# SSD heads in two bursts of four over five in-place slots, and the last LayerNorm by pairs of tiles with four pairs centred on GpSimd

**Profile.** How to read it: one execution, slowest core, us unless ns; L and a number is a source line. 1 busy time by engine, 2 the same in 40 slices (tenths; PEclk the granted TensorE clock), 3 DMA queues, 4 the chain that set the end, 5 groups by cost and what they waited for, 6 DMA issues and landing times.

```text
span 2134.8 us, 47746 instructions
## 1 busy us (share of the span) xinstructions
PE 2114.7 (99%) x17432; PEld 2090.7 (98%) x17432; DVE 1476.1 (69%) x2374; ACT 1140.3 (53%) x1687; POOL 157.1 (7%) x294
## 2 busy tenths in 40 slices
PE   9999999999999999999999999999999999999996
PEld 8999999999999999999999999999999999999996
DVE  8788877888698988544445776976666666444445
ACT  6666566665555554434344455666656665433333
POOL 1000000000002333000000010001111110000000
PEclk9999999999999999999999999999999999999998
DMA  7555555455557998555556575468888887555552
GB/s 283 188 174 173 190 186 173 163 180 189 189 188 226 310 299 280 178 177 180 182 178 207 177 272 204 160 229 279 280 287 283 274 287 244 177 186 178 178 179 99
DMA packets 125362, 451.78 MB, mean 212 GB/s; under 512 B 16056, under 2 KB 16312, under 8 KB 124232
## 3 DMA queue, kind: packets, MB, share of 16 engines
q1 hardware_dynamic: 101232, 366.41, 50.6%
q0 software_dynamic: 24048, 84.20, 12.8%
HBM read 427.87 MB, written 23.99 MB: 212 GB/s over the span
## 4 chain that ended last, share of the span: by engine, by line
PE 96%; DVE 2%; ACT 1%; DMA 1%; issue 0%; ACTq 0%; POOL 0%; DVEq 0%; SPq 0%
PE G L385 26%; PE G L386 26%; PE G L387 26%; PE M L385 4%; PE M L386 4%; PE M L387 4%; PE M L495 1%; DVE sb_wlo L1382 1%; PE M L505 1%; DMA sb_raw<-in_wstream 0%; DVE sb_resid L1666 0%; ACT sb_whi L856 0%; PE M L496 0%; PE M L480 0%; ACT sb_resid L1109 0%
## 5 line engine op out<-in xcount | busy, mean ns | idle before, releaser
L1382 DVE TENSOR_TENSOR sb_wlo<-sb_raw,sb_whi 128x1024 fp32r<-128x1024 f32 x688 | 836.0, 1223 | 585.7 <-ACT sb_whi L856 584.9
L856 ACT ACTIVATE sb_whi<-sb_raw 128x1024 fp32r<-128x1024 f32 x688 | 722.6, 1057 | 738.5 <-PE G L387 614.7
L385 PE MATMUL G<-sb_xH,sb_whi 128*128 128x264 f32 (+1 forms) x3072 | 876.8, 285 | 1.2 <-DVE sb_wlo L1382 0.7
L387 PE MATMUL G<-sb_xH,sb_wlo 128*128 128x264 f32 (+1 forms) x3072 | 872.6, 284 | 0.0
L386 PE MATMUL G<-sb_xL,sb_whi 128*128 128x264 f32 (+1 forms) x3072 | 872.2, 284 | 0.0
L385 PEld LDWEIGHTS G<-sb_xH,sb_whi 128*128 128x128 f32 x3072 | 578.9, 188 | 7.9 <-issue 4.8
L386 PEld LDWEIGHTS G<-sb_xL,sb_whi 128*128 128x128 f32 x3072 | 578.7, 188 | 0.0
L387 PEld LDWEIGHTS G<-sb_xH,sb_wlo 128*128 128x128 f32 x3072 | 578.5, 188 | 0.0
L386 PE MATMUL G<-sb_hL,sb_whi 128*128 128x264 f32 x704 | 200.2, 284 | 0.0
L387 PE MATMUL G<-sb_hH,sb_wlo 128*128 128x264 f32 x704 | 199.8, 284 | 0.0
L385 PE MATMUL G<-sb_hH,sb_whi 128*128 128x264 f32 x704 | 199.3, 283 | 0.0
(11 more groups left out here) (366 smaller groups left out, 2964.2 us busy)
## 6 DMA issues: line engine op xcount, KB each, us to landing
sb_raw<-in_wstream SPq DMA_DIRECT2D x688, 512.0 KB, 3.9
sb_st<-in_state_ssd POOLq DMA_DIRECT2D x32, 512.0 KB, 6.1
out_new_ssd_s<-sb_st POOLq DMA_DIRECT2D x32, 512.0 KB, 4.0
sb_tmp<-in_state_ssd POOLq DMA_DIRECT2D x34, 256.0 KB, 5.0
sb_cumbc<-scr_cum POOLq DMA_DIRECT2D x8, 1024.0 KB, 5.0
sb_resid<-in_state_ssd POOLq DMA_DIRECT2D x30, 256.0 KB, 4.4
sb_kc<-in_kc POOLq DMA_DIRECT2D x8, 512.0 KB, 8.3
sb_vc<-in_vc POOLq DMA_DIRECT2D x8, 512.0 KB, 5.8
```

The source lines that it names most:

```text
L385: pe.matmul(out, w, kH, start=start, stop=False)
L387: return pe.matmul(out, wlo[:, slot, col:col + P], kH, start=False, stop=stop)
L856: act.activation(whi[:, slot, :], raw[:, slot, :], ACT.Copy).then_inc(hi_ready, 1)
L1382: dve.tensor_tensor(wlo[:, slot, :], raw[:, slot, :], whi[:, slot, :].bitcast(F32), ALU.subtract)\
```

**Old kernel.**

- median time: 2136.77 us (2135.85 to 2136.92, three runs)
- the profiled execution: its time, its span: 2136.4 us, 2134.8 us
- TensorE busy: 2114.7 us, 99%
- VectorE busy: 1476.1 us, 69%
- ScalarE busy: 1140.3 us, 53%
- GpSimd busy: 157.1 us, 7%
- chain that ended last, TensorE's share: 96%

**Task.**

```python
def step(state, inp):                     # one chunk of 128 tokens
    xdt_k, dA_k, b_k, c_k = inp
    cum = jnp.cumsum(dA_k, axis=1)
    seg = cum[:, :, None] - cum[:, None, :]
    decay = jnp.where(causal, jnp.exp(jnp.where(causal, seg, 0.0)), 0.0)
    cb = jnp.einsum('blgn,bsgn->blsg', c_k, b_k)
    y_diag = jnp.einsum('blsg,blsgh,bsghp->blghp', cb, decay, xdt_k)
    ...

def layer_norm(x, g, b):
    mu = jnp.mean(x, axis=-1, keepdims=True)
    var = jnp.mean(jnp.square(x - mu), axis=-1, keepdims=True)
    return (x - mu) * lax.rsqrt(var + LN_EPS) * g + b

f = swiglu(x, lp['w_ffn_gate'], lp['w_ffn_up'], lp['w_ffn_down'])
x = layer_norm(ALPHA * x + f, lp['ln_ffn_g'], lp['ln_ffn_b'])   # last step
```

**Modification.** E and MM become one tensor EM with five slots; the exponential and the mask product are written in place. TensorE takes the heads in two bursts of four, behind the sixth and the eighth unit of the z block, each pair with both first matmuls before both second ones; VectorE and ScalarE prepare heads 0 to 1, 2 to 4 and 5 to 7 in turn. In the last norm the sums of tile 14 are added on VectorE ahead of TensorE's sums, the variance comes before the first centring, the norm goes by pairs of tiles with its total and its reciprocal read from PSUM, and GpSimd subtracts the mean of pairs 2 to 5.

```diff
@@ -79,6 +79,7 @@
 U_F1 = (FT // 2) * 8
 U_F2 = 8 * (FT // 4)
 N_MISC = 3
+HEAD_SLOTS = 5
 N_FIRST = 3
 WARM_UP = 14
 LN = ("mix", "mem", "ffn")
...
@@ -253,10 +254,10 @@
         YB = 2 * YT * T * 4
         yH, yL = overlay(0, yH=([P, YT, T], F32R), yL=([P, YT, T], F32R))
-        (zs, cumbc, xdt, BT, CTt, cbm, cmask, E, MM, Btok, bcs, R, cacc, dttok, ncum, wtok, dts, chist) = overlay(
+        (zs, cumbc, xdt, BT, CTt, cbm, cmask, EM, Btok, bcs, R, cacc, dttok, ncum, wtok, dts, chist) = overlay(
             YB, zs=([P, XPG, T],), cumbc=([P, HPG, SEQ],), xdt=([P, 2, HPG * 64],),
-            BT=([P, T],), CTt=([P, T],), cbm=([P, 384],), cmask=([P, 384],), E=([P, 2, 384],),
-            MM=([P, 3, 384],), Btok=([P, 2, P],), bcs=([NSAMP, 2 * P],),
+            BT=([P, T],), CTt=([P, T],), cbm=([P, 384],), cmask=([P, 384],), EM=([P, HEAD_SLOTS, 384],),
+            Btok=([P, 2, P],), bcs=([NSAMP, 2 * P],),
             R=([P, 2, CONV_W - 1 + T],), cacc=([P, 2, T],), dttok=([P, 2, HEADS],), ncum=([P, 2, HEADS],),
             wtok=([P, 2, HEADS],), dts=([P, YT, 2 * NSAMP],), chist=([P, CT, NSAMP],))
         SG = GROUPS * NSAMP
...
@@ -367,7 +368,7 @@
                 if c < 7:
                     sp.wait_ge(s["xn_ready"], 16 + c + 1)
                 else:
-                    sp.wait_ge(s["zn_ready"], 13)
+                    sp.wait_ge(s["zn_ready"], 16)
                 sp.dma_start(o["yT"][:, c * 2 * T:(c + 1) * 2 * T], flat(resid[:, 2 * c:2 * c + 2, :]))\
                     .then_inc(s["y_out"], 16)
             sp.wait_ge(s["y_out"], 16 * 8)
...
@@ -486,15 +487,19 @@
                 pe.matmul(M[3][:, 0:SEQ], BT[:, 0:P], CTt[:, 0:SEQ], start=True, stop=True)
                 pe.matmul(M[3][:, SEQ:384], BT[:, P:SEQ], CTt[:, P:SEQ], start=True, stop=True).then_inc(s["cb_ps"], 1)
-            def head(h):
-
-                if h == 0:
+            def head_pair(h0):
+
+                if h0 == 0:
                     pe.wait_ge(s["xdt_ready"], t["xdt"].add(2))
-                pe.wait_ge(s["m_ready"], t["m"].add())
-                out = M[h // 4][64 * (h % 2):64 * (h % 2) + 64, (h // 2 % 2) * SEQ:(h // 2 % 2) * SEQ + SEQ]
-                pe.matmul(out, xdt[:, 0, h * 64:h * 64 + 64], MM[:, h % 3, 0:SEQ], start=True, stop=False)
-                pe.matmul(out[:, P:SEQ], xdt[:, 1, h * 64:h * 64 + 64], MM[:, h % 3, SEQ:384],
-                          start=False, stop=True).then_inc(s["y_done"], 1)
+                pe.wait_ge(s["m_ready"], t["m"].add(2))
+                outs = [M[h // 4][64 * (h % 2):64 * (h % 2) + 64, (h // 2 % 2) * SEQ:(h // 2 % 2) * SEQ + SEQ]
+                        for h in (h0, h0 + 1)]
+                for h in (h0, h0 + 1):
+                    pe.matmul(outs[h - h0], xdt[:, 0, h * 64:h * 64 + 64], EM[:, h % HEAD_SLOTS, 0:SEQ],
+                              start=True, stop=False)
+                for h in (h0, h0 + 1):
+                    pe.matmul(outs[h - h0][:, P:SEQ], xdt[:, 1, h * 64:h * 64 + 64], EM[:, h % HEAD_SLOTS, SEQ:384],
+                              start=False, stop=True).then_inc(s["y_done"], 1)
             def state():
...
@@ -516,7 +521,7 @@
                 pe.wait_ge(s["raw_ready"], t["raw"].add(2))
                 block_units(xH, xL, KT, SETS[0], between=lambda q: token_major() if q == 2 else None)
                 pe.wait_ge(s["raw_ready"], t["raw"].add(2))
-                block_units(xH, xL, KT, SETS[1], between=lambda q: [head(2 * q), head(2 * q + 1)])
+                block_units(xH, xL, KT, SETS[1], between=lambda q: [head_pair(2 * q - 2), head_pair(2 * q)] if q % 2 else None)
             def bcx_blocks():
                 pe.wait_ge(s["z_ready"], t["z"].add(2))
...
@@ -653,14 +658,10 @@
                 for k in range(2):
                     pe.wait_ge(s["dsum_ready"], 4 + k + 1)
                     add(k, SUMS[2][:, k, 0, :], start=True)
-                for j in range(2):
-                    pe.wait_ge(s["res_ready"], 24 + j)
-                    sums_done = add(0, resid[:, KT - 2 + j, :], stop=j == 1)
-                    if j == 1:
-                        sums_done.then_inc(s["ln_sum"], 1)
-                    pe.wait_ge(s["dsq_ready"], 24 + j)
-                    squares_done = add(1, SQUARES[2][:, 1, j, :], stop=j == 1)
-                squares_done.then_inc(s["ln_sq"], 1)
+                pe.wait_ge(s["res_ready"], 25)
+                add(0, resid[:, KT - 1, :], stop=True).then_inc(s["ln_sum"], 1)
+                pe.wait_ge(s["dsq_ready"], 25)
+                add(1, SQUARES[2][:, 1, 1, :], stop=True).then_inc(s["ln_sq"], 1)
             project(0, mixH, mixL, KT, 2, lambda q: pe.wait_ge(s["mix_lo"], 2 * KT + 4 * (q + 1)))
...
@@ -889,11 +890,11 @@
                 for k in range(2):
                     act.activation(zs[:, 2 * j + k, :], SETS[j][k][:, 0:T], ACT.Silu).then_inc(s["z_ready"], 1)
-            def heads(h0):
-
-                for h in (h0, h0 + 1):
+            def exps(first, n):
+
+                for h in range(first, first + n):
                     act.wait_ge(s["seg_ready"], START["seg_ready"] + t["e"].add())
-                    act.activation(E[:, h % 2, :], E[:, h % 2, :], ACT.Exp).then_inc(s["e_ready"], 1)
+                    act.activation(EM[:, h % HEAD_SLOTS, :], EM[:, h % HEAD_SLOTS, :], ACT.Exp).then_inc(s["e_ready"], 1)
             DESTS = [[BT[:, :], CTt[:, :]], [xs[:, 0, :], xs[:, 1, :]], [xs[:, 2, :], xs[:, 3, :]]]
...
@@ -904,18 +905,16 @@
             def group(last=False):
                 split(2)
-                heads(0)
+                exps(0, 2)
                 act.wait_ge(s["btok_ps"], t["btok"].add())
                 act.activation(flat(Btok[:, :, :]), M[2][:, 0:256], ACT.Copy).then_inc(s["btok_sb"], 1)
                 act.activation(bcs[:, :], M[2][0:NSAMP, 256:512], ACT.Copy).then_inc(s["bc_rows"], 1)
                 split(2)
-                heads(2)
+                exps(2, 3)
                 z_block(0)
                 split(1)
-                heads(4)
-                split(1)
-                heads(6)
-                split(2)
+                exps(5, 3)
+                split(3)
                 z_block(1)
                 split(3)
                 for i in range(XPG):
...
@@ -1348,12 +1347,15 @@
                 act.wait_ge(s["res_ready"], 24 + j)
                 act.activation(SQUARES[2][:, 1, j, :], resid[:, KT - 2 + j, :], ACT.Square).then_inc(s["dsq_ready"], 1)
             act.wait_ge(s["ln_sum"], 3)
+            act.activation(RSTD[2][:, :], STAT[2][0][:, 0:T], ACT.Square, scale=1.0 / D_MODEL).then_inc(s["mean_ready"], 1)
             act.activation(MEAN[2][:, :], STAT[2][0][:, 0:T], ACT.Copy, scale=1.0 / D_MODEL).then_inc(s["mean_ready"], 1)
-            act.activation(RSTD[2][:, :], STAT[2][0][:, 0:T], ACT.Square, scale=1.0 / D_MODEL).then_inc(s["mean_ready"], 1)
             ln_sd(2)
-            for c in range(3):
-                ln_affine(2, c)
-            ln_affine(2, 3, tiles=2)
+            for p in range(7):
+                act.wait_ge(s["zn_ready"], 8 + p + 1)
+                for k in (2 * p, 2 * p + 1):
+                    last = act.activation(resid[:, k, :], resid[:, k, :], ACT.Identity, scale=vcol("ln_ffn_g", k),
+                                          bias=vcol("ln_ffn_b", k))
+                last.then_inc(s["xn_ready"], 1)
         @block.vector
...
@@ -1488,32 +1490,27 @@
             finished(4)
             conv_block()
-            def heads(h0, parts=(0, 1)):
-
-
-                if 0 in parts:
-                    exponents(h0)
-                if 1 in parts:
-                    for h in (h0, h0 + 1):
-                        m = t["m"]
-                        if h >= 3:
-
-                            dve.wait_ge(s["y_done"], m.now(2))
-                        dve.wait_ge(s["e_ready"], m.add())
-                        dve.tensor_tensor(MM[:, h % 3, :], E[:, h % 2, :], cbm[:, :], ALU.mult).then_inc(s["m_ready"], 1)
-
-            def exponents(h0):
-                if h0 == 0:
+            def exponents(first, n):
+
+                if first == 0:
                     dve.wait_ge(s["cum_in"], t["cum"].add() * 16)
-                for h in (h0, h0 + 1):
-                    if h >= 2:
-
-                        dve.wait_ge(s["m_ready"], t["m"].now(1 - h % 2))
+                for h in range(first, first + n):
+                    if h >= HEAD_SLOTS:
+
+                        dve.wait_ge(s["y_done"], t["m"].now(2 * HEAD_SLOTS - 1 - h))
                     hc = t["g"].now() * HPG + h
-                    n = [ncum[:, b, hc:hc + 1] if isinstance(hc, int) else ncum[:, b, bass.ds(hc, 1)] for b in range(2)]
-                    dve.tensor_scalar(E[:, h % 2, 0:SEQ], cumbc[:, h, :], n[0], 0.0, ALU.add, ALU.min)
-                    dve.tensor_scalar(E[:, h % 2, SEQ:384], cumbc[:, h, P:SEQ], n[1], 0.0, ALU.add, ALU.min)\
+                    n_ = [ncum[:, b, hc:hc + 1] if isinstance(hc, int) else ncum[:, b, bass.ds(hc, 1)] for b in range(2)]
```

(95 more changed lines are left out.)

**Forecast.** TensorE was taken to bound the SSD stage, with the last norm as the program's open end. From 2136.8 us, 4.0 for the heads and 2.7 for the norm came off, giving 2130.1 us, range 2126.5 to 2134.0.

**Outcome.** The kernel needs nearly the same time, 0.27% less.

The changed kernel takes 2130.81 us (median of 11 runs, 2129.86 to 2133.63) against 2136.83 us before; the ratio is 0.9973, with a 95% interval of 0.9965 to 0.9981. That is 6.0 us less. The profiled execution took 2132.07 us, 1.26 us above the median.

The account below looks back on a forecast made before the run.

Parts of the forecast that it names:

- the way in and out of a pair of heads: SSD groups on TensorE: each avoided interruption saves 0.2 us out and about 0.1 us in, twice a group.
- The order within a pair: SSD heads on TensorE: first matmuls already run ahead of second ones, so the new order is given nothing.
- a wait of 0.3 us: Preparation of heads 5 to 7: the last product comes 0.3 us after TensorE could take it, eating part of the saving.
- Half a microsecond a group: SSD stage: the saving kept for each group after a short TensorE wait, 0.5 us.
- Eight times: SSD stage: the 0.5 us saving was counted in all eight groups, 4 us in all.
- The last norm, 2.7 us: End of the program: earlier sums, GpSimd's share and the cost of smaller pieces, counted together as 2.7 us saved.
- GpSimd's four pairs: Last norm: GpSimd takes four of eight pairs off VectorE, two chunks of 1.26 us, saving 2.5 us.
- the earlier sums: Last norm: TensorE's sum of tile 15 needs two fewer matmuls ahead and can start about 1.1 us sooner.
- smaller pieces: Last norm: smaller pieces and the variance put first give about 0.9 us back.
- ScalarE's gain and bias: Last norm: 14 operations at 0.505 us, expected to end together with VectorE.
- nothing more is to be had: Last norm: with ScalarE and VectorE ending together, no saving beyond the 2.7 us counted.
- The strongest way to the other side: SSD stage: exps, splits and products land 1.5 us later, TensorE waits in all eight groups, about 2141.5 us; slower 0.06.

**Why the prediction was right, and where its terms were off.**

The main cause of the measured 6.0 us is two separate savings: fewer interruptions of the large matmuls by the SSD heads, with the heads' part alone 3.5 us, and a shorter last norm, with the norm's part alone 3.05 us; from the start of its sums to the end the changed kernel takes 2.67 us less. The forecast was 6.7 us, 4.0 and 2.7. The mechanism was right in both parts; several sizes were not, and some of their errors met by luck.

- *An interruption has a price of its own.* The prediction put the way in and out of a pair of heads at about 0.3 us, and two of four saved in each group. Shown, and a little larger: a group took 66.39 us with the four stops of before, and, with the unit split behind the last heads' products, 66.03 us with three stops and 65.67 with two. Each stop is 0.36 us, and the third one cost the kernel 3.1 us.
- *The order within a pair gives nothing.* It was argued that both first matmuls already ran ahead of both second ones. With the old order put back in the changed kernel the time was 2130.62 us against 2130.81. Two heads fill 64 columns each, and side by side they took 0.43 + 0.22 us. On the same chain one 128-column matmul of 256 and one of 128 elements also take 0.43 + 0.22 us. The Trainium skill (TensorE: Matmul & The Clock Gate, section Why this matters for your kernels) says that matmuls with few output columns should be put at distinct column groups, so that they run at once; the trace agrees by these two sums.
- *TensorE waits for the last heads.* The chain of exponentials, splits and products was laid end to end, and a wait of 0.3 us forecast in the second burst. It was 0.22 us (0.65 in place of 0.43). With the unit split behind the last products in place of ahead of them it was gone, and a group fell from 65.89 to 65.67 us.
- *Half a microsecond a group.* A group fell from 66.39 to 65.89 us, the 0.5 us that was kept. That hit is in part luck: the prediction's own terms, 0.6 us saved and a wait of 0.3, leave 0.3 us, and it gave no reason for taking off only 0.1. Measured were 0.72 (two stops of 0.36) less 0.22.
- *Eight times.* The multiplication by eight is the term that was mis-sized. In the run where VectorE centred all pairs, an execution of the changed heads in which all weights came in time, the first group gave 0.04 us from its transposes to its state matmul (32.34 against 32.38): the preparation there ran, by the chain, straight behind the convolution ahead of the group, and TensorE stood 0.32 us ahead of the second burst for the last heads' products and took 0.65 us for the second pair as in the later groups. In the kernel before it stood for none. In the profiled execution of the whole change a weight transfer of 11.24 us ended only at 59.93 us, TensorE stood 1.53 us at the same place, and the first state matmul came 1.40 us later than before. With the split moved behind the last products the wait was gone there too, and the first group gave 0.72 us like the others; that execution had no transfer so late. Why the transfer came late, in the profiled executions of the whole change and of the heads alone, is not shown. Seven groups gave 3.49 us, and the heads about 3.5 where 4.0 was forecast.
- *The last norm, 2.7 us.* It was 2.67, but of other parts than forecast, which is luck too. GpSimd's four pairs were put at 2.5 us and gave 2.11: without GpSimd the last stretch took 18.21 us against 16.10. The rest, the earlier sums less what smaller pieces cost, was put at 1.1 - 0.9 = 0.2 us and gave 0.56 (18.77 to 18.21). The sum of tile 15 came 0.90 us behind the first of the sums in place of 1.79, so 0.89 us sooner and not 1.1; by subtraction the smaller pieces cost about 0.3 us and not 0.9, which no run tried by itself. ScalarE's gain and bias and VectorE were forecast to end together, and did, at 2127.33 and 2127.15 us. The forecast that nothing more is to be had was not tried: the chain of the norm is VectorE's, with a reciprocal of 1.79 us, until 2121.21 us, and ScalarE's only from there.
- *GpSimd against VectorE.* GpSimd took 5.07 us for four pairs, 1.27 each; VectorE takes 0.70 us for one pair. GpSimd was idle before, and done 0.4 us after ScalarE's line had begun to run without a gap. VectorE's scalings of these pairs ran without a wait for it, so its pace cost nothing. The Trainium skill (GPSIMD Engine Reference, section 4.1 Engine selection) puts GpSimd at about half VectorE's speed for two inputs; 1.27 against 0.70 is 1.8, near it.

The strongest way to the other side, a preparation that comes too late in every group, did happen in small: 0.22 us in each of the later groups and more in the first. It took a third of what the bursts save (2 x 0.36 us a group), and not all of it. That end was put at about 2141.5 us; 1.5 us in each of eight groups on top of the forecast 2130.1 would be 2142.1.

**What to carry to other kernels.**

Where small matmuls break into a stream of large ones on the busiest engine, the number of breaks has a price beside the work in them, here 0.36 us each; gather them, and see that what feeds the gathered work does not stand behind other work in its engine's order. A saving for one round is read in the steady rounds; multiply it by the rounds only after a look at the first, where the helpers may still be late. At the end of a program, an idle slow engine is worth its work if it is done before the fast one needs it.

**What the runs showed of the hardware that was not expected.**

In the kernel with the old order, the program gives TensorE the first and the second matmul of one head and then of the other; in the trace's records all four parts of the two first matmuls (0.59 us) still come ahead of the four of the second ones (0.22 us). The two heads' first records start within 0.02 us of each other. Matmuls that fill different halves of the columns started out of the program's order in these records. What decides it was not tried.
